# The projections of the sample's 32 tokens: four chunks of k in four groups of 32 partitions, then one product with a 0/1 matrix

**Profile.** The page is one execution under the profiler, slowest core; times in us unless marked ns, Lnnn a source line. Parts: engine busy times, 40 slices in busy tenths (PEclk is TensorE's granted clock), DMA queues, the critical chain, the costliest instruction groups (busy, mean ns, idle before and its releaser), DMA issues. The chain is left out here.

```text
span 3288.3 us, 49647 instructions
## 1 busy us (share of the span) xinstructions
PE 3099.4 (94%) x19778; PEld 2693.8 (82%) x19778; DVE 1483.2 (45%) x3351; ACT 1053.8 (32%) x2053; POOL 761.4 (23%) x558
## 2 busy tenths in 40 slices
PE   6999899889899999999989999999899999999997
PEld 5776766558899999999867667565699999999996
DVE  4468675546711121122654785755664111111336
ACT  2346535545311111011222665354542111111122
POOL 3002013215412122243200110313243222122530
PEclk8999999999999999999989999899899999999998
DMA  5111106553211111122211111356512111111223
GB/s 165 40 47 39 45 30 240 199 173 116 68 46 46 48 50 45 46 64 92 90 53 32 42 42 50 144 172 229 167 49 63 45 46 46 52 46 50 67 98 128
DMA packets 259642, 271.96 MB, mean 83 GB/s; under 512 B 25809, under 2 KB 230666, under 8 KB 259402
## 3 DMA queue, kind: packets, MB, share of 16 engines
q1 hardware_dynamic: 237898, 195.27, 19.0%
q0 software_dynamic: 21504, 73.41, 6.5%
HBM read 233.66 MB, written 34.98 MB: 82 GB/s over the span
## 5 line engine op out<-in xcount | busy, mean ns | idle before, releaser
L2048 PE MATMUL ps<-act_hi,w_hi 128*128 128x352 f32 x2112 | 684.0, 324 | 4.3 <-DVE act_lo L2440 3.8
L2048 PE MATMUL ps<-act_lo,w_hi 128*128 128x352 f32 x2112 | 677.0, 321 | 0.0
L2048 PE MATMUL ps<-act_hi,w_lo 128*128 128x352 f32 x2112 | 676.6, 320 | 0.0
L2364 POOL TENSOR_TENSOR w_lo<-w_raw,w_hi 128x1024 fp32r<-128x1024 f32 x132 | 317.2, 2405 | 995.1 <-ACT w_hi L2225 995.0
L714 PE MATMUL ps<-w_in_slots,hT 128*128 128x256 f32 (+3 forms) x2304 | 508.0, 377 | 19.5 <-issue 12.6
L714 PEld LDWEIGHTS ps<-w_in_slots,hT 128*128 128x128 f32 (+1 forms) x2304 | 405.8, 186 | 97.5 <-issue 25.0
L2048 PEld LDWEIGHTS ps<-act_hi,w_hi 128*128 128x128 f32 x2112 | 396.2, 188 | 9.6 <-DVE act_lo L2440 5.9
L2453 DVE TENSOR_TENSOR a_raw<-ps,silu 128x352 f32<-128x352 f32 x132 | 69.2, 524 | 741.9 <-PE ps L2048 738.1
L2048 PEld LDWEIGHTS ps<-act_lo,w_hi 128*128 128x128 f32 x2112 | 396.8, 188 | 0.4
L2048 PEld LDWEIGHTS ps<-act_hi,w_lo 128*128 128x128 f32 x2112 | 396.0, 187 | 0.0
L2048 PE MATMUL ps<-a_hi,w_hi 128*128 128x352 f32 x1056 | 346.6, 328 | 0.0
(11 more groups left out here) (336 smaller groups left out, 4364.1 us busy)
## 6 DMA issues: line engine op xcount, KB each, us to landing
w_raw<-in_w_gate SPq DMA_DIRECT2D x44, 512.0 KB, 3.9
w_raw<-in_w_up SPq DMA_DIRECT2D x44, 512.0 KB, 3.9
w_raw<-in_w_down SPq DMA_DIRECT2D x44, 512.0 KB, 3.8
w_in_slots<-in_w_in SPq DMA_DIRECT2D x19, 1024.0 KB, 5.3
xpark<-xT SPq DMA_DIRECT2D x12, 1408.0 KB, 5.6
xT<-xpark SPq DMA_DIRECT2D x6, 1408.0 KB, 15.6
hT<-xpark SPq DMA_DIRECT2D x6, 1408.0 KB, 14.3
wo_raw<-in_w_o SPq DMA_DIRECT2D x16, 512.0 KB, 5.5
```

What stands on the lines that cost most here:

```text
L2048: ins = pe.matmul(bank(b), w, x, start=first and i == 0, stop=end and i == 2)
L2364: pool.tensor_tensor(w_lo[slot(j)][:, 0:K, :], w_raw[slot(j)][:, 0:K, :], w_hi[slot(j)][:, 0:K, :].bitcast(F32), ALU.subtract).then_inc(w_ ...
```

**Starting point.**

| | before |
|---|---|
| median of 3 runs | 3286.13 us |
| the profiled execution: its time / its span | 3290.03 / 3288.3 us |
| PE busy | 3099.4 us (94%) |
| DVE busy | 1483.2 us (45%) |
| ACT busy | 1053.8 us (32%) |
| POOL busy | 761.4 us (23%) |
| granted TensorE clock, mean | 0.975 |
| L714, products of the units in ROWS | 2304 matmul instructions, 508.0 us busy |

**Reference program.**

```python
def split_proj(h, w_in):
    offs = np.cumsum(SPLIT_SIZES)[:-1].tolist()
    return jnp.split(h @ w_in, offs, axis=-1)

for l in range(DEPTH):                                    # DEPTH = 2
    mp, sp = mixer_prompt(rmsnorm(xp, g_pre_mix[l]), *mixw)
    xp = finish(xp, mp, *ffw)
    ms, ss = mixer_sample(rmsnorm(xs, g_pre_mix[l]), ...)
    ...
# D_MODEL = 1024; h is (1024, 1024) for the prompt and (32, 1024) for the sample, both float32
# the projection has 2980 columns
```

**Change tried.** At the first tile of a block (`n == 0`) TensorE also computes the sample's products: chunk k of eight goes to the 32 PSUM partitions of group k % 4, in columns 256 and up of the same bank, so each group sums two chunks. ACT copies these 128 partitions to a new buffer `part` before it unloads the tile itself. At the sample's own unit one product of `part` with `sum_heads`, a 128x32 matrix of 0 and 1 that adds the four groups, takes the place of the eight. The allowance of the sample's unit in `due` goes from 3500 to 1500.

```diff
+    part = sb("sample_part", [P, GW])
...
+    part_kept = s("part_kept")
...
-        due += (3500 - (900 if i in rope_at else 0)) if units[i][0] in ROWS else 4300
+        due += ((3500 if units[i][1] < PT else 1500) - (900 if i in rope_at else 0)) if units[i][0] in ROWS else 4300
...
                 if g in ROWS:
                     m, w = tok(n), sum(x for _, x in blocks[g])
+                    if n == 0:
+
+                        for k in range(KC):
+                            pe.matmul(ps[k % 4 * NS:k % 4 * NS + NS, bank[i], GW:GW + w], hT[:, k, cols(PT)], W[:, g % 2, k, 0:w],
+                                            start=(k < 4), stop=(k >= 4), skip_group_check=True)
+                    if n == PT:
+                        pe.wait_ge(in_, NCONST)
+                        pe.wait_ge(part_kept, ROWS.index(g) + 1)
+                        pe.matmul(ps[:m, bank[i], 0:w], sum_heads[:, :], part[:, 0:w], start=True, stop=True).then_inc(proj_done, 1)
+                        return
                     for k in range(KC):
...
                 if g in ROWS:
                     m = tok(n)
+                    if n == 0:
+                        w = sum(x for _, x in blocks[g])
+                        act.activation(part[:, 0:w], ps[:, bank[i], GW:GW + w], ACT.Copy).then_inc(part_kept, 1)
                     src = ps[:m, bank[i], :]
```

**Effect.** Run time went up by 0.61%.

| | before | changed |
|---|---|---|
| median | 3286.24 us | 3306.51 us |
| range | 3285.95 to 3287.79 | 3303.12 to 3310.41 |
| the profiled execution: its time / its span | 3290.03 / 3288.3 us | 3307.67 / 3305.9 us |
| PE busy | 3099.4 us | 3078.7 us |
| granted TensorE clock, mean | 0.975 | 0.970 |

The changed kernel is slower: the ratio of its times to those of before is 1.0061, with a 95% interval of 1.005 to 1.0072. I had forecast 3265 us.

A forecast was written before the change was run, and what follows sets the result against it. TensorE, nearly always busy, was taken to set the projection's time until the masks at its end; 16.8 us a layer, less 1.5, 2 to 3 and 2 us, left about 10.5, 21 in all: 3265 us, range 3254 to 3277 us.

The forecast's parts named there:

- the saving itself: Sample units in the projection: 2.2 us less for each of seven blocks, 1.4 us for the first, 16.8 us a layer.
- The first step of the prediction that failed: Masks at the projection's end: the lower allowance pushes about 10 us of jobs later, the tail grows some 2 us a layer.
- The second step that failed: Roped six-bank blocks of the projection: TensorE's waits for ACT's copies give back 2 to 3 us of the saving.
- The feared opposite: Changed products: four groups don't overlap, cost 3.6 us plus 0.45 us for the sum; about 3295 us, slower given 0.03.

**Why the prediction was wrong.**

The forecast was a gain. The shorter sample units (a unit is one accumulated product that TensorE works off; each of the eight blocks of columns has one for the sample's 32 tokens) were to save 16.8 us a layer; 1.5 us of it went to new waits beside the index scores, 2 to 3 us to waits for ACT's copies, 2 us to a later end of the masks. That made about 10.5 us a layer and 3265 us. The kernel took 3306.51 us, 41.5 us more. Two terms failed, each measured by a run of its own, and a third, the saving itself, was put somewhat too high.

**The main cause of the slower time: the lower allowance moved the masks behind two more units.** The change lowers the number that decides how many background jobs stand behind each unit, from 3500 to 1500 for the sample's units. Put into the kernel before alone, with the products untouched, it gave 3306.06 us, against 3286.54 us; the changed kernel has 3306.51 us. Taken out of the changed kernel alone, it gave back 12 of the 20 us (3294.64 us). The first mask stands behind the multiplication of unit 88 instead of 86. DVE takes its work in order and waits for TensorE's product there, so the chain of masks on DVE, POOL and ACT, which ends the phase, begins and ends some 9.5 us later. TensorE's wait for it grew from 3.21 to 12.76 us in the first layer and from 3.23 to 12.77 us in the second.

**The first step of the prediction that failed** was the sentence that the lower allowance makes the tail of the phase grow by "some 2 us a layer". The mechanism was named, that the masks already ended the phase and that about 10 us of jobs move back, but no working was given for its size. It measured 9.6 us a layer: nearly all of the 10 us came out at the end. The rows for it stood in the trace before. DVE had waited 4.21 us for TensorE right ahead of the first mask, and from there on hardly stood still: such a chain moves back by each unit that it is put behind.

**The second step that failed is the larger part of the distance to the forecast**: the time given back in the three roped blocks that use six banks, CK, BQ and BK, where TensorE transposes each tile and ACT copies the transposes out. I gave back 2 to 3 us a layer for ACT's copies. With the products changed and the allowance as before, so without the later masks, the prediction's own terms give about 3261 us; measured were 3294.64 us, 34 us more and 8 us above the kernel before. Three times a layer one step of the background search stood on ACT between the unloading of tile 7, the last prompt tile, and the copy of the transposes. The 3.64 us of the sample's unit had lain over it. With the unit at 0.62 us the waits behind it went from 0.77, 1.96 and 0.77 us to 3.79, 4.98 and 3.79 us: 3.02 us more each, the whole of the time saved. The 1.07 us of the moved products came on top, and so did a lower clock after the wait. These are stretches of the changed kernel around the wait that ended at 219.19 us (stretch and its length; busy time of each engine, in the order PE, PEld, DVE, ACT, POOL; then the granted clock, DMA share and GB/s):

```profile
214.80:219.20 4.40, 0.61 (x4) 0.15 (x3) 4.09 (x12) 4.40 (x9) 0.00 (x0) 1.00 0.09 30
219.20:221.00 1.80, 1.80 (x19) 0.65 (x19) 1.17 (x9) 0.49 (x2) 0.00 (x0) 0.72 0.00 0
221.00:223.00 2.00, 2.00 (x9) 1.64 (x6) 0.00 (x0) 0.00 (x0) 0.00 (x0) 0.50 0.32 51
223.00:225.00 2.00, 2.00 (x10) 1.73 (x9) 0.00 (x0) 0.00 (x0) 0.00 (x0) 0.89 1.16 328
```

The clock falls from 1.00 to 0.50, from 2.4 to 1.2 GHz, and is at 0.89 after that; the moved products took 1.52 instead of 1.07 us and the next unit 4.91 instead of 3.72 us, 1.6 us together. The Trainium skill, page "TensorE: Matmul & The Clock Gate", section "What's actually happening", names these two levels and lays the change to how busy TensorE has been; the trace agrees: TensorE was busy for 0.61 of the 4.40 us ahead of the fall. With the old allowance, TensorE waited 24.7 us for ACT in the first layer's phase, against 16.2 us in the kernel before, and lost 6.0 us more to the lower clock: the moved products and the unit behind each of the three waits took 20.35 us in all, and 14.37 us once the waits were gone. The term given as 2 to 3 us measured 14.5 us.

When the search step was moved from behind tile 7 to behind the sample's unit, with the old allowance, the waits and the slow stretches went and the kernel took 3261.75 us, 33 us less. The same move in the kernel before gave 3286.07 us, no change, so it was the short unit that made the step's place matter. That 3261.75 us is close to the 3261 us of the prediction's terms is luck: the move also took away the three smaller waits that the kernel before had.

**The saving itself was put too high.** With the background jobs moved behind the projection in both kernels, the changed one was 21.1 us faster (3613.98 against 3635.11 us), 10.6 us a layer, where the terms that still apply there, 16.8 less 1.5 us, give 15.3. From one start to the next the moved products take 1.00 and the sum 0.54 us, against the 3.54 us that I had taken for the unit, so each of seven blocks saves 2.0 us and not 2.2. The first, narrower block saves 0.6 us and not 1.4, for its moved products stand at the very start of the phase, where the granted clock was 0.50. Behind the sample's units of the first and the second block TensorE waited 1.25 and 1.30 us for DVE and ACT, waits that weren't there before, 2.55 us where I gave 1.5. That makes about 12 us; why it is 10.6 was not traced.

**What was right.** The four groups of 32 partitions overlap, 1.07 us where I had 0.9, and the sum takes 0.62 us where I had 0.45. The feared opposite, groups that don't overlap, did not happen. The gain was there: with the jobs well placed the kernel was 25 us faster than before. The order of the jobs lost it.

The two losses do not add up: allowance alone 19.5 us, products alone 8.1 us, both together 20.3 us. It is not that a late TensorE no longer matters once the masks end the phase: the first mask waits for TensorE's product, and with TensorE 1.7 us later (431.01 against 429.30 us) the attention began 1.7 us later too (500.84 against 499.12 us), behind the same wait of 12.76 us. A part of it shows in the first layer: with the changed products TensorE reached its last stretch 4.7 us later than before with the old allowance (433.92 us), but only 1.8 us later with the new one, so the new order of the jobs also spared TensorE some time. The rest was not separated.

How the 33 us of the last step divide shows in the first layer, where the attention began 20.7 us earlier: 1.7 us were there when the phase began, 12.8 us are shorter waits for ACT (24.7 against 11.9 us), and 6.0 us are the slow stretches behind the three waits. The second layer's phase was 14.6 us shorter.

**What to carry to other kernels.**

Where other engines' work is placed by hand between the units of a busy engine, a unit that gets shorter changes more than its own time: ask what lay under it, and which copy the next instruction of the busy engine waits for. Where a chain of jobs ends the phase, look at what its first job waits for and count by how many units a new schedule moves it; if it waits for the busy engine's product, each is a whole unit's time at the end. Change the products and the schedule one at a time, or the gain of one is hidden under the loss of the other.

**What the runs showed of the hardware.**

Products with 32 stationary columns each, four groups of partitions side by side in one bank, took 1.07 us for 16 float32 instructions of 256 columns, against 3.64 us for the same 16 in one group; that they accumulate two chunks each did not hinder the overlap. In the changed kernel the waits of 3.79 to 4.98 us were each followed by a granted clock of 0.50 (the same 16 instructions then took 1.52 to 1.94 us), while after the waits of 0.77 and 1.96 us in the kernel before the next unit took 3.62 us. The kernel before shows the fall as well: behind a wait of 5.23 us for ACT that ended at 208.83 us the clock was at 0.50 and the next unit took 5.08 us.
